# A decoder layer on eight cores: later weight splits, and plain float32 for the second halves of the gate products

### What is the reference?

```
h = rms_norm(x); proj = h @ w_in        # q, k, v of 3 attention groups, HGRN2's q f i og, gates
y_attn = three dilated windowed attentions with T5 bias, merged by softmax denominators
y_hgrn = gated linear recurrence, normed, times silu(og)
gates  = sigmoid(gate columns)          # (S, 2, 1024)
merged = gates0 * (y_attn @ w_branch_attn) + gates1 * (y_hgrn @ w_branch_hgrn)
x = x + rms_norm(merged @ w_out)
x = x + rms_norm(conv_ffn(rms_norm(x)))  # w_up, causal conv of width 3, gelu gate, w_down
```

### What was edited?

Five edits. (1) `OG1`, `G1`, `G3`, `G5`, `G7` and `D10` become whole units; their operand is `late_whole`, which POOL computes as x times the pre-norm gain (new semaphore `xq_whole`), and for D10 `a_raw`. The ring of high parts is replanned by it. (2) `split_ahead` never goes past G7 before BH0; BH0, BH1, WO0 and WO2 are split in quarters of 512 columns, one behind each of the four z steps of a V unit; U0 is split at BH1, U2 at WO2. (3) the `qpad` copy of a group is one instruction for four. (4) `keep_warm(2, 2)` goes. (5) the D10 products run with the weight halves inside the loop over the tiles, so that half 0 and half 1 close one behind the other.

```diff
-EXTRA_HI = {HI_AFTER_PAST: 3, HI_AFTER_PAST + 1: 4, HI_AFTER_PV: 5}
+EXTRA_HI = {HI_AFTER_PAST: 3, HI_AFTER_PAST + 2: 4, HI_AFTER_PV: 5}
+WHOLE = (("OG", 1), ("G", 1), ("G", 3), ("G", 5), ("G", 7), ("D", PAIRS - 1))
 def whole_weights(n):
-    return UNITS[n][0] in VALUES + ("BA",) or UNITS[n][0] in ("WO", "U") and UNITS[n][1] % 2 == 1
+    name, i = UNITS[n]
+    return name in VALUES + ("BA",) or name in ("WO", "U") and i % 2 == 1 or (name, i) in WHOLE
...
-SPLIT_WITH = {AT["G", 6]: AT["BH", 0], AT["G", 7]: AT["BH", 1], AT["V1", 0]: AT["BH", 1], AT["V1", 1]: AT["WO", 0],
-              AT["V2", 0]: AT["WO", 0], AT["V2", 1]: AT["WO", 2], AT["BH", 0]: AT["WO", 2], AT["BA", 0]: AT["U", 0],
-              AT["BH", 1]: AT["U", 2], AT["BA", 1]: AT["U", 2], AT["WO", 0]: AT["U", 2], AT["WO", 2]: AT["U", 2],
-              AT["WO", 1]: AT["U", 2]}
+QUARTERS = {AT["V1", 0]: AT["BH", 0], AT["V1", 1]: AT["BH", 1], AT["V2", 0]: AT["WO", 0], AT["V2", 1]: AT["WO", 2]}
 def split_ahead(n):
-    if n in SPLIT_WITH:
-        return SPLIT_WITH[n]
+    if n < AT["BH", 0]:
+        return min(n + (2 if n < HI_AFTER_PAST - 2 else 3), AT["G", 7])
+    if n < AT["WO", 3]:
+        return AT["WO", 2] if n < AT["BH", 1] else AT["U", 0] if n < AT["WO", 2] else AT["U", 2]
...
+            pool.wait_ge(x_split, KC)
+            pool.tensor_tensor(late_whole[:, :, :], x_raw[:, 4:, Q0:], along(p("pre")[:, 4:], QN), ALU.mult).then_inc(xq_whole, 1)
...
+                            to, cols = QUARTERS[n], slice(512 * k, 512 * k + 512)
+                            if k == 0:
+                                act.wait_ge(landed[SLOT[to]], 16 * SLOT_USE[to])
+                                act.wait_ge(unit_done, done(HI_BEFORE[to]))
+                            tell(act.activation(w_hi[HI[to]][:, cols], raw[SLOT[to]][:, cols], ACT.Copy),
+                                 hi_done if k == 3 else quarter_hi)
+                            highs[0] = to + 1
...
-                if n in DOWN_AFTER:
+                if DOWN_AFTER.get(n, PAIRS - 1) < PAIRS - 1:
...
+                if n == AT["K1", 0]:
+                    dve.wait_ge(xq_whole, 1)
...
-                    for t in range(HH):
-                        run(dve.tensor_copy(qpad[g][:, t, :, 0:QJ - 1], residues(src[:, t, HALO:])[:, :, ::-1]))
+                    run(dve.tensor_copy(qpad[g][:, :, :, 0:QJ - 1], src[:, :, HALO:].rearrange("p t (u r) -> p t r u", r=RES)[:, :, :, ::-1]))
...
+                            to, cols = QUARTERS[n], slice(512 * k, 512 * k + 512)
+                            if k == 3:
+                                low_part(to, cols)
+                            else:
+                                dve.wait_ge(quarter_hi, 3 * (m // 4) + k + 1)
+                                run(dve.tensor_tensor(w_lo[SLOT[to]][:, cols], raw[SLOT[to]][:, cols],
+                                                      w_hi[HI[to]][:, cols].bitcast(F32), ALU.subtract))
+                            lows[0] = to + 1
...
+                    elif name in ("OG", "G"):
+                        pe.wait_ge(xq_whole, 1)
+                        src = late_whole
...
+                if i == PAIRS - 1:
+                    for f in range(2):
+                        pe.wait_ge(a_ready, 2 * i + f + 1)
+                        for half in range(2):
+                            at = 1024 * f + 512 * half
+                            ins = pe.matmul(ps[0:OWN, 6 + half, :], a_raw[i % 2][:, f, :], raw[SLOT[n]][:, at:at + 512],
+                                            start=False, stop=f == 1, skip_group_check=True)
+                            if f == 1:
+                                ins.then_inc(half_done, 1)
+                    return
...
-            keep_warm(2, 2)
```

More of the change, by code:

```diff
@@ L181 @@
 HI, HI_BEFORE, _ = slot_plan(BASE_HI, EXTRA_HI, whole_weights)
-SPLIT_WITH = {AT["G", 6]: AT["BH", 0], AT["G", 7]: AT["BH", 1], AT["V1", 0]: AT["BH", 1], AT["V1", 1]: AT["WO", 0],
-              AT["V2", 0]: AT["WO", 0], AT["V2", 1]: AT["WO", 2], AT["BH", 0]: AT["WO", 2], AT["BA", 0]: AT["U", 0],
-              AT["BH", 1]: AT["U", 2], AT["BA", 1]: AT["U", 2], AT["WO", 0]: AT["U", 2], AT["WO", 2]: AT["U", 2],
-              AT["WO", 1]: AT["U", 2]}
+QUARTERS = {AT["V1", 0]: AT["BH", 0], AT["V1", 1]: AT["BH", 1], AT["V2", 0]: AT["WO", 0], AT["V2", 1]: AT["WO", 2]}
 def split_ahead(n):
-    if n in SPLIT_WITH:
-        return SPLIT_WITH[n]
+    if n < AT["BH", 0]:
+        return min(n + (2 if n < HI_AFTER_PAST - 2 else 3), AT["G", 7])
+    if n < AT["WO", 3]:
+        return AT["WO", 2] if n < AT["BH", 1] else AT["U", 0] if n < AT["WO", 2] else AT["U", 2]
     if n >= AT["U", 2 * PAIRS - 2] and n < AT["D", PAIRS - 1 - DOWN_LAG]:
         return AT["D", PAIRS - 2]
[L196 to L199, removed]
+    return min(N_UNITS - 1, n + 5)
 KT_AFTER = {AT["I", 1] + t: t for t in range(4)}
@@ L396, in build @@
         piece_hi, piece_lo = sem("piece_hi"), sem("piece_lo")
+        quarter_hi, xq_whole = sem("quarter_hi"), sem("xq_whole")
         par_landed, con_landed, xres_landed, rel_landed, norms_landed = (
@@ L1202, in down_unit @@
                         a = a_hl[i % DOWN_LAG][:, f, :]
-                        opens, closes = i == 0 and f == 0, i == PAIRS - 1 and f == 1
+                        opens = i == 0 and f == 0
                         hi, lo = weights(n, 2, f, slice(512 * half, 512 * half + 512))
@@ L1208, in down_unit @@
                         if not opens:
[L1209 to L1213, removed]
+                            ins = pe.matmul(ps[:, 6 + half, :], a, hi, start=False, stop=False, skip_group_check=True)
+                ins.then_inc(unit_done, 1)
             def turn(dst, src, tiles):
```

### What did one profiled run look like?

One profiled execution on the slowest core, in us unless ns is written; L12 is line 12 of the kernel. 1 busy time (PEld: TensorE's weight loads), 2 busy tenths in 40 slices (PEclk: granted clock), 3 DMA queues, 4 the chain that ended last, 5 costly groups with the idle time before them and its releaser, 6 DMA issues.

```text
span 399.9 us, 5502 instructions; the slowest of 8 cores (395.4 to 399.9 us)
## 1 busy us (share of the span) xinstructions
PE 359.7 (90%) x2144; PEld 248.9 (62%) x2144; DVE 267.1 (67%) x350; ACT 181.2 (45%) x207; POOL 15.8 (4%) x29
## 2 busy tenths in 40 slices
PE   6999997999999999898695899954999999999953
PEld 2787996788688787785453889422344455455530
DVE  3684999662694478789884252624265999999963
ACT  2870374520512253549944334201136767567631
POOL 0001170000000100000000000200000000000000
PEclk9999999999998999999989799995999999999998
DMA  6993069621435996989959053895978999997000
GB/s 165 268 307 137 22 168 218 223 107 43 152 121 185 301 333 238 338 281 345 293 187 308 34 180 138 209 300 208 307 291 302 328 329 336 335 350 284 0 0 26
DMA packets 14313, 86.95 MB, mean 217 GB/s; under 512 B 1880, under 2 KB 2008, under 8 KB 4816
## 3 DMA queue, kind: packets, MB, share of 16 engines
q1 hardware_dynamic: 13088, 83.56, 63.3%
q0 software_dynamic: 1056, 2.95, 3.7%
q10 hardware_dynamic: 144, 0.10, 0.1%
HBM read 86.31 MB, written 0.28 MB: 217 GB/s over the span
## 4 chain that ended last, share of the span: by engine, by line
PE 68%; DVE 17%; DMA 6%; ACT 6%; issue 2%; DVEq 0%; ACTq 0%
PE ps L1017 13%; PE ps L1018 13%; PE ps L1019 13%; PE ps L1181 10%; DMA raw<-in_stream 6%; DVE w_lo L712 6%; PE ps L1138 4%; ACT w_hi L544 3%; PE ps L1147 3%; PE ps L1081 2%; PE ps L1074 2%; PE ps L1207 1%; PE ps L1209 1%; PE ps L1258 1%; PE ps L1217 1%
## 5 line engine op out<-in xcount | busy, mean ns | idle before, releaser
L712 DVE TENSOR_TENSOR w_lo<-raw,w_hi 128x2048 fp32r<-128x2048 f32 x54 | 123.8, 2292 | 32.5 <-ACT w_hi L544 31.2
L544 ACT ACTIVATE w_hi<-raw 128x2048 fp32r<-128x2048 f32 x54 | 103.4, 1915 | 51.6 <-DMA raw<-in_stream 29.8
L1017 PE MATMUL ps<-w_hi,act_hi 128*66 128x512 f32 x124 | 52.7, 425 | 5.6 <-DVE w_lo L712 4.6
L1018 PE MATMUL ps<-w_lo,act_hi 128*66 128x512 f32 x124 | 50.3, 406 | 0.0
L1019 PE MATMUL ps<-w_hi,act_lo 128*66 128x512 f32 x124 | 50.1, 404 | 0.0
L1017 PE MATMUL ps<-xw_hi,w_hi 128*128 128x512 f32 (+1 forms) x128 | 47.7, 373 | 0.0
L1018 PE MATMUL ps<-xw_lo,w_hi 128*128 128x512 f32 (+1 forms) x128 | 46.9, 367 | 0.0
L1019 PE MATMUL ps<-xw_hi,w_lo 128*128 128x512 f32 (+1 forms) x128 | 46.8, 366 | 0.0
L1181 PE MATMUL ps<-raw,late_whole 128*66 128x512 f32 x104 | 46.6, 592 | 0.0
L1017 PEld LDWEIGHTS ps<-w_hi,act_hi 128*66 128x66 f32 x124 | 17.6, 142 | 18.5 <-DVE w_lo L712 5.1
L1017 PE MATMUL ps<-w_hi,xw_hi 128*128 128x256 f32 (+1 forms) x96 | 27.3, 285 | 1.4 <-DVE HF L821 1.4
(11 more groups left out here) (197 smaller groups left out, 474.3 us busy)
## 6 DMA issues: line engine op xcount, KB each, us to landing
raw<-in_stream SPq DMA_DIRECT2D x73, 1024.0 KB, 8.3
x_raw<-in_xT SPq DMA_DIRECT2D x8, 256.0 KB, 7.3
x_tok<-in_xt SPq DMA_DIRECT2D x1, 2048.0 KB, 15.0
raw<-in_stream SPq DMA_DIRECT2D x4, 256.0 KB, 7.2
raw<-in_stream SPq DMA_DIRECT2D x2, 512.0 KB, 10.5
table<-lines_scratch POOLq DMA_DIRECT2D x8, 128.0 KB, 8.7
table<-lines_scratch POOLq DMA_DIRECT2D x4, 194.0 KB, 7.8
con<-in_consts SPq DMA_DIRECT2D x1, 338.5 KB, 11.3
```

The source lines that it names most:

```text
L544: tell(act.activation(w_hi[HI[n]][:, :], raw[SLOT[n]][:, :], ACT.Copy), hi_done)
L712: tell(dve.tensor_tensor(w_lo[SLOT[n]][:, cols], raw[SLOT[n]][:, cols], w_hi[HI[n]][:, cols].bitcast(F32), ALU.subtract), lo_done)
L1017: pe.matmul(dst, w[0], m[0], start=first and i == 0, stop=False)
L1018: pe.matmul(dst, w[0], m[1], start=False, stop=False)
```

### What were the times without the change?

| | us |
|---|---|
| median of 3 runs | 403.73 (400.71, 403.73, 404.43) |
| the profiled execution | 401.75 |
| its span on the slowest core (core 5) | 399.9 |
| spans of all cores | 395.4 to 399.9 |
| PE busy | 359.7 (90%) |
| DVE busy | 267.1 (67%) |
| ACT busy | 181.2 (45%) |
| weights and other reads from HBM | 86.31 MB, 217 GB/s over the span |

### Did it help?

Run time went down by 5.9%.

The changed kernel takes 378.98 us (median of 4 runs, 378.38 to 380.57); the kernel before, run beside it, 403.73. Medians and ratios leave out the few executions in a slower state, such as a fourth one of the kernel before at 415.9 us, in which the cores of one die, where they are on record, show a mean granted clock of 0.80 to 0.93. The ratio is 0.941, 95% interval 0.934 to 0.948: faster, by about 24 us. The forecast was 380.5. The profiled execution went from 401.75 to 378.92 us, 22.8 us less, where the sum said 22.4.

What follows compares the result with a forecast made beforehand. PE was taken as the bound, losing time to waits and low clock behind badly placed splits. Gains 0.5 + 2.5 + 7.2 + 11.3 - 0.8 + 2.0 - 0.3 = 22.4 us from mean 402.96 gave 380.5, range 375 to 388.

Steps and rivals of the forecast that it cites:

- What bounds the kernel: PE's idle or low-clock spells, such as the hole of 265.1 to 275.1 us, from DVE behind splits lacking weights.
- V stage, 28.7 us: Four V units: 28.7 us instead of 35.95, 7.2 gained, with 0.5 us set as the cost of quartered splits.
- 16 x 0.35 us: V stage: ACT's and DVE's steps follow one another, 2.1 us for 1.75, adding 5.6 us; 385.5 in all, chance 0.10.
- G stage, gain 2.5 us: G stage: 4.2 us of idle time and 1.6 of clock saved, 3.3 paid for five whole units.
- V's end to U0, gain 11.3 us: From V's end to U0: WO hole gone, residual late next; U0 at 282.1 us instead of 293.4.
- the residual isn't late: Before U0: the residual lands in time, so the kernel takes 376 to 378 us; chance 0.08.
- Transfers, cost 0.8 us: U and D pairs: weight transfers lose ground on the earlier PE; cost 0.8 us, bounds 0 and 5.
- That rival's time: U and D pairs: transfers become the bound and D9 lands 4.8 us later; 385.5 us in all, chance 0.14.
- The end, gain 2.0: D10 to the folds: low part and two keep-warm matmuls go, folds end near 390.8 us; 2.0 gained, between 1 and 3.
- qpad, gain 0.5: Ahead of the near scores: one copy instruction for four leaves out three starts; 0.5 us gained, between 0 and 1.
- POOL, cost 0.3: POOL's product before the bias lines: about 1 us, hidden up to 13.9, with 0.3 us lost on DVE beside it.
- the rival of 62 us: POOL's product at the root's pace takes 62 us and delays ACT's copy by 48; 428 us in all, chance 0.04.

Runs made afterwards that it cites:

- eightfold run: The changed kernel with POOL's product computed eight times in a row, each behind the one before; 381.95 us, ratio 0.951 to the kernel before.
- the kernel with the residual first: The changed kernel with POOL issuing the residual's load ahead of the three norm weights, each with its own semaphore; 379.68 us, ratio 0.946.
- the one with one piece: The changed kernel with each V unit's split done in one piece behind its first z, not in four quarters; 397.63 us, ratio 0.990.

### Why was the prediction right, and where its terms were off?

**What bounds the kernel.** Right, and shown by moving the splits alone. The hole of 10 us and the slow start of V were DVE standing behind splits without weights. Placing the splits alone gives 16.2 us, and putting two of them back takes 9.3 us again (31.6 to 40.9 in the stage).

**V stage, 28.7 us.** Measured 28.79. The stage takes 28.8 us on every core, and PE's waits in it add up to 0.2 us, so the quarters cost no more than the 0.5 set for them. DVE in order of time, core 4:

```profile
212.53 0.50 DVE L928 TENSOR_SCALAR z<-ps,par 128x272 f32<-128x272 f32 x1 [5.47 <-PE ps L1157]
213.78 0.69 DVE L935 TENSOR_TENSOR w_lo<-raw,w_hi 128x512 fp32r<-128x512 f32 x1 [0.75 <-ACT w_hi L622]
214.51 0.50 DVE L928 TENSOR_SCALAR z<-ps,par 128x272 f32<-128x272 f32 x1
```

A z, a quarter and the next z follow one another here without PE standing still. The rival (16 x 0.35 us, from each engine's step coming behind the other's) did not come about.

**G stage, gain 2.5 us.** Measured 3.09 on the slowest cores, 2.95 by the medians. The term was a little small: G3 and all behind it run without a wait, and nothing of the idle time is left. The window of core 5 up to V:

```profile
181.20:209.75 28.55, 28.55 (x117) 14.76 (x116) 16.24 (x32) 13.47 (x24) 0.00 (x0) 1.00 1.00 325
```

PE is busy for all of it at full clock. The clock's part was sized rightly: core 5 spent 3.4 us at the lower level in this stage before, which is 1.7 us lost, against 1.6 set. The 0.5 us beyond the sum weren't traced to one of its terms. The Trainium skill (TensorE: Matmul & The Clock Gate, Seeing it yourself) has a limiter at 13/16 of the clock for three or more cores of a die with dense matmuls. In the profiled execution PE is busy for 27.00 of 27.00 us from 181 to 208 us on all eight cores, and the granted clock is 1.00 on each: the trace does not agree.

**V's end to U0, gain 11.3 us.** Measured 12.1 from slowest to slowest. This is the step that missed. The prediction ended the stage by the residual, DVE's work behind it, and then 4.8 us taken from the earlier trace rows. Those 4.8 us hold keep-warm passes of 4.3 us that wait for WO3 and not for DVE, so they run beside DVE's work and not behind it. The stage ends by WO3's end plus 5.9 us, and the residual adds 0.3 us on one core and nothing on seven, where 1.3 had been set. On that one core U0 came 9.1 us after the landing, where the prediction's path has 9.8. (Its 2.9 us lost in the window of 5.9 us at 0.54 is 2.7 by its own figures.) That it would be DVE's next wait (at L964 now) was right, from 255.94 to 263.02 on core 4; that it would set U0 was not. The prediction's own 12.6, "if the residual came early enough", is what core 5 gained against itself (44.01 to 31.64, 12.4). The rival "the residual isn't late" (a chance of 0.08, 376 to 378 us) describes the mechanism better than the forecast did, though its time is too low: what took the residual's place is the keep-warm, with DVE's work on WO3 close behind, and taking four of its ten passes out costs more than it gives. That the total came out close owes something to luck, since this stage's miss and the first stage's below go against each other.

**Transfers, cost 0.8 us.** Nothing. U0 to output fell by 1.72 us where forecast 2.0 - 0.8 = 1.2, and D9's weights were not waited for. The queue is full (342 GB/s in the pairs) and just does, which the rival had against it. (That rival's time, 380.5 + 4.8, is 385.3 and not 385.5; nothing hangs on it.)

**The end, gain 2.0.** 1.7 to 1.8, and by the run with the keep-warm put back it is those two matmuls. Not foreseen was that on two of eight cores the clock falls behind the wait for D9's operand and takes 1.6 us back. Cores 0, 1 and 3 of the kernel before had it too (104.3 us in the stage against 102.3), where the prediction read core 5 alone.

**qpad, gain 0.5; POOL, cost 0.3.** The wait ahead of the near scores fell from 1.37 to 0.79 us, 0.6; no run has this edit by itself. The product costs nothing that shows at its place: 168.49 against 168.43 us. By the eightfold run it takes about 1.1 us, 2.4 times the 0.44 us or so that DVE would take by its 0.43 us for an addition of 256 elements (L1008). The Trainium skill (GPSIMD Engine Reference, 4.1 Engine selection) has about twice, which gave the estimate of 0.7; the run decides. The value of "about 1 us" fits, and the rival of 62 us was far off, as its own remark said of the root's fixed part.

**The sum.** 22.4 forecast, 22.8 measured (23.1 between the marks), with errors that partly cancel: G +0.6, V's end to U0 +0.8, transfers and end together +0.5, and against them 1.2 us for a slowest core whose first stage is longer (0.2 gained by forecast, 1.0 lost). The base taken for the absolute time, 402.96, is the mean of the same three runs of before; the changed kernel's mean is 379.2, so by means the gain is 23.7, 1.3 more than forecast.

### What carries over to other kernels?

An engine's queue runs in order, so a preparation for later work belongs behind the point at which its data has landed, and in pieces short enough for the time that the step beside it leaves; find such places by following the chain past the wait to the transfer. Where the chain passes through keep-warm or other filler, ask what that filler waits for before carrying its length to another schedule. And price a wait of PE with the clock behind it as well: several edits here were worth more, or less, by the clock than by the wait.

### What was not expected of the hardware?

- One idle spell of 2.4 us ahead of D9 is followed by 3.4 us at the lower clock level (0.66 as a mean over 5 us) on some cores and not on others, with the same instructions at the same places: two of eight in both profiled executions of the changed kernel, half of them in the kernel with the residual first, all eight in the one with one piece. Why these was not settled. Waits of 0.59 and 1.47 us near each other did not do it on any core.
- PE busy for 1.15 of 2.50 us at the end of six keep-warm passes and ahead of U0 was followed by 3.4 us at the lower level on seven cores. With ten passes ahead it fell there on one core in all profiled executions, core 7 of the kernel with one piece, where the residual was late and PE stood 1.04 us for `h2`; two cores of the kernel with filler ahead of D9 stood as long and kept their clock.
- With one piece per split, waits of 2.9 to 3.1 us were followed by the lower level in some units and not in others, so that the same 12.0 us of waiting cost 12.8 us on one core and 18.0 on another.
- DVE's scans take 1.3 to 2 times as long beside POOL's products (1.33 against 1.02, 1.50 against 0.74), while its low part of 2048 elements beside the first of them keeps its 2.29 us.
